# The last expert pair written out, and the first retention products moved next to the residual sums

### What does this kernel compute?

```python
x = first_block(...)                      # ends with the experts and a norm
x = second_block(x, ...)                  # begins with the retention mixer

def first_block(...):
    ...
    u = rmsnorm(h, norm_ffn_g[l]).reshape(b * t, d)
    h = h + hier_moe(u, ...)              # 32 experts, 2 per token, 1024 -> 512 -> 1024
    return rmsnorm(h, norm_final_g)[:, N_META:]

def expert_block(args):
    xe, e = args
    hid = jax.nn.silu(xe @ w1[e]) * (xe @ w3[e])
    return hid @ w2[e]

def second_block(x, meta, ...):
    h = jnp.concatenate([zeros, meta, x], axis=1)
    hn = rmsnorm_2(h, norm_mix_g[0])
    h = h + retention_mixer(hn, ...)      # proj = hn @ w_in; q, k rotated; ...
```

### What does the change do?

The last expert pair is taken out of the loop on TensorE, ScalarE and VectorE and written out without its dispatch. Inside it, ScalarE makes the high part of slab 14 in four pieces, into a region of its own (`WHX`), and VectorE the first two remainders. Slab 14 comes in four transfers, and slab 15 is requested during that pair. The residual sums, the splits of the activations, and the products of units 0 and 1 are interleaved block by block; units 2 and 3 follow. Slab 15's remainder is made in four pieces around the first rotation. The sums over the meta tokens' squares move from TensorE to GpSimd. Products whose result is not used (`keep_busy`) stand at four places of the routing and at one after the last pair.

```diff
-            slab(N_FIRST)
+            for q in range(4):
+                c = slice(1024 * q, 1024 * q + 1024)
+                load(RAWX[:, c], a["ret_qk"][0][:, c], raw_first[q])
             load(rot[:], a["rot_mla"], tab2_in)
             load(cosw[:], a["cos_ret"], tab2_in)
             load(sinw[:], a["sin_ret"], tab2_in)
+            sp.wait_ge(xht_done, items + 1)
+            slab(N_FIRST + 1)
 
...
+            def keep_busy(bank, n):
+
+                for _ in range(n):
+                    pe.matmul(bank[:, 0:P], ones[:], ones[:], start=True, stop=True, skip_group_check=True)
 
...
+            keep_busy(sbank(0), 2)
             pe.wait_ge(rt_m, 1)
...
+            keep_busy(sbank(0), 1)
             pe.wait_ge(rt_m, 2)
...
+            keep_busy(sbank(0), 3)
             pe.wait_ge(rt_m, 3)
...
+            keep_busy(sbank(0), 10)
             pe.wait_ge(perm_done, 2)
             pe.wait_ge(rank_free, 1)
             dispatch(True)
...
+            def expert_pair(i, final=False):
 
                 pe.wait_ge(xw_done, i + 2)
                 hidden(i, 0)
-                pe.wait_ge(perm_done, i + 4)
-                dispatch()
+                if not final:
+                    pe.wait_ge(perm_done, i + 4)
+                    dispatch()
                 hidden(i, 1)
...
-            with pe.Fori(4, items, 2) as i:
+            with pe.Fori(4, last, 2) as i:
                 expert_pair(i)
+            expert_pair(last, True)
             pe.nop().then_inc(moe_hidden, 1)
 
-            pe.wait_ge(msq_done, 1)
-            pe.wait_ge(sq_done, 17)
-            for k in range(KB):
-                pe.matmul(sbank(1)[:, 0:META], ones[:], MSQ[:, k, :], start=(k == 0), stop=(k == KB - 1))
-
-            def first_units(us, ks):
-
-                wh, wl = WH[N_FIRST % 2], wl_of(N_FIRST)
-                for k in ks:
-                    pe.wait_ge(nhi_done, 8 + k + 1)
-                    pe.wait_ge(nlo_done, 8 + k + 1)
-                    for u in us:
-                        if k == 0:
-                            if u < 3:
-                                pe.wait_ge(lo_piece, 12 + u + 1)
-                            else:
-                                slab_ready(N_FIRST)
-                        c = (u * KB + k) * P
-                        for j, (w, x) in enumerate(((wh, UH), (wh, UL), (wl, UH))):
-                            mm = pe.matmul(gbank(UNIT0["rqk"] + u)[:, 0:T], w[:, c:c + P], x[:, k, :],
-                                           start=(k == 0 and j == 0), stop=(k == KB - 1 and j == 2))
-                        if k == KB - 1:
-                            mm.then_inc(unit_done, 1)
+            pe.wait_ge(xm_done, 3)
+            pe.wait_ge(xye_done, last + 4)
+            pe.matmul(sbank(1)[:, 0:META], ones[:], MSQ[:, 0, :], start=True, stop=True)
+            keep_busy(sbank(2), 10)
+
+            def first_units(us, k):
+
+                wh, wl = wh_of(N_FIRST), wl_of(N_FIRST)
+                pe.wait_ge(nhi_done, 8 + k + 1)
+                pe.wait_ge(nlo_done, 8 + k + 1)
+                for u in us:
+                    c = (u * KB + k) * P
+                    for j, (w, x) in enumerate(((wh, UH), (wh, UL), (wl, UH))):
+                        mm = pe.matmul(gbank(UNIT0["rqk"] + u)[:, 0:T], w[:, c:c + P], x[:, k, :],
+                                       start=(k == 0 and j == 0), stop=(k == KB - 1 and j == 2))
+                    if k == KB - 1:
+                        mm.then_inc(unit_done, 1)
 
             def both_norms(k):
 
@@ -1101,26 +1115,26 @@
 
             pe.wait_ge(g2_done, 2)
             n = N_FIRST
-            for u in range(4):
-                bank_free(UNIT0["rqk"] + u)
-            both_norms(0)
-            first_units((0, 1), range(0, 1))
-            both_norms(1)
-            first_units((0, 1), range(1, 2))
-            both_norms(2)
-            first_units((0, 1), range(2, 3))
-            both_norms(3)
-            first_units((0, 1), range(3, 4))
-            both_norms(4)
-            first_units((2, 3), range(0, 4))
-            for k in range(5, KB):
+            pe.wait_ge(moe_out, 4)
+            pe.wait_ge(lo_piece, 14)
+            for k in range(KB):
+                first_units((0, 1), k)
                 both_norms(k)
-            first_units(range(4), range(4, KB))
-            total(8, NACC1, sbank(2), META)
+            pe.wait_ge(moe_out, 8)
+            slab_ready(n)
+            for k in range(KB):
+                first_units((2, 3), k)
             for h in range(1, RH):
-                slab_ready(n + h)
+                if h > 1:
+                    slab_ready(n + h)
                 for u in range(4):
+                    if h == 1 and u < 3:
+                        pe.wait_ge(lo_piece, 15 + u + 1)
+                    elif h == 1:
+                        slab_ready(n + h)
                     product(UNIT0["rqk"] + 4 * h + u, n + h, 8 * u, KB, *U)
+                    if h == 1 and u == 0:
+                        total(8, NACC1, sbank(2), META)
                 if h == 1:
                     scale_columns(rs_done, 1)
             n = FIRST_SLAB["ret_v"]
...
 
-                if q == 0:
+                if n == N_FIRST:
+                    act.wait_ge(raw_first[q], 16 * 2)
+                elif q == 0:
                     act.wait_ge(raw_full[n % 3], loads(n))
                     act.wait_ge(unit_done, SLAB_UNITS[n - 2])
                 w = SLABS[n][1] * P // 4
                 c = slice(w * q, w * q + w)
-                act.activation(WH[n % 2][:, c], raw(n)[:, c], ACT.Copy)\
+                act.activation(wh_of(n)[:, c], raw(n)[:, c], ACT.Copy)\
                     .then_inc(hi_piece if q < 3 else hi_done, 1)
 
             def squares(dst, src, nb=1):
...
-            with act.Fori(4, items, 2) as i:
+            act.wait_ge(xm_done, 2)
+            act.activation(UH[:, :, 0:META], XM[:], ACT.Copy).then_inc(meta_hi, 1)
+            with act.Fori(4, last, 2) as i:
                 expert_pair(i)
-
+            gate(last, 0)
+            gate(last, 1)
+            turned(last, 0)
+            outputs(last, 0)
+            turned(last, 1)
             hi_part(N_FIRST, 0)
-            act.wait_ge(xm_done, 2)
-            act.activation(UH[:, :, 0:META], XM[:], ACT.Copy)
+            hi_part(N_FIRST, 1)
+            outputs(last, 1)
+            hi_part(N_FIRST, 2)
+            hi_part(N_FIRST, 3)
+
             for m in range(KB):
                 act.wait_ge(moe_out, m + 1)
                 act.activation(UH[:, m, META:], H[:, m, META:], ACT.Copy, scale=GFG[:, m:m + 1]).then_inc(nhi_done, 1)
                 act.activation(SQ3[:, m, META:], H[:, m, META:], ACT.Square).then_inc(sq_done, 1)
-                if m in (0, 2, 3):
-                    hi_part(N_FIRST, 1 + max(0, m - 1))
-            hi(N_FIRST + 1)
+            for q in range(4):
+                hi_part(N_FIRST + 1, q)
             norms[0] += 1
...
 
             expert_pair(2)
-            with dve.Fori(4, items, 2) as i:
+            dve.wait_ge(meta_hi, 1)
+            dve.tensor_tensor(UL[:, :, 0:META], XM[:], UH[:, :, 0:META].bitcast(F32), ALU.subtract)
+            with dve.Fori(4, last, 2) as i:
                 expert_pair(i)
-            dve.wait_ge(xc_done, items + 2)
+            weights(last, 0)
+            weights(last, 1)
+            gated(last, 0)
+            gated(last, 1)
+            lo_part(N_FIRST, 0)
+            lo_part(N_FIRST, 1)
+            dve.wait_ge(xc_done, last + 4)
+
             def split_of_sum(m):
 
                 dve.wait_ge(nhi_done, 8 + m + 1)
-                if m == 0:
-                    dve.tensor_tensor(UL[:, :, 0:META], XM[:], UH[:, :, 0:META].bitcast(F32), ALU.subtract)
                 dve.scalar_tensor_tensor(out=UL[:, m, META:], in0=H[:, m, META:], scalar=GFG[:, m:m + 1],
                                          in1=UH[:, m, META:].bitcast(F32), op0=ALU.mult, op1=ALU.subtract)\
                     .then_inc(nlo_done, 1)
 
-            for m in range(8):
+            def add_experts(m):
+
                 dve.tensor_tensor(H[:, m, META:], gbank(m // 2)[:, SEQ * (m % 2):SEQ * (m % 2) + SEQ],
                                   H[:, m, META:], ALU.add).then_inc(moe_out, 1)
+
+            for i in range(4):
+                add_experts(i)
+            for i in range(4, 8):
+                split_of_sum(i - 4)
+                add_experts(i)
             dve.wait_ge(moe_out, 8)
             freeing(dve.nop(), 5)
-            lo_part(N_FIRST, 0)
-            split_of_sum(0)
-            lo_part(N_FIRST, 1)
-            for m in range(1, 4):
-                split_of_sum(m)
+            for i in range(4, 8):
+                split_of_sum(i)
             lo_part(N_FIRST, 2)
             lo_part(N_FIRST, 3)
-            for m in range(4, 8):
-                split_of_sum(m)
+            lo_part(N_FIRST + 1, 0)
             inverse()
             dve.wait_ge(tab2_in, 48)
```

(53 more changed lines are left out.)

### Where does the old version spend its time?

How to read it: one execution, slowest core, us unless ns; L and a number is a source line. 1 busy time by engine, 2 the same in 40 slices (tenths; PEclk the granted TensorE clock), 3 DMA queues, 4 the chain that set the end, 5 groups by cost and what they waited for, 6 DMA issues and landing times.

```text
span 1555.1 us, 27615 instructions
## 1 busy us (share of the span) xinstructions
PE 1388.3 (89%) x11858; PEld 1167.3 (75%) x11858; DVE 720.4 (46%) x1208; ACT 527.0 (34%) x813; POOL 210.8 (14%) x173
## 2 busy tenths in 40 slices
PE   7999899897677677677999989999999999999997
PEld 7998568664344344344887979999999876899997
DVE  5365665421111121122764665555556564565644
ACT  6346453110000010012334444444345433544442
POOL 5132002100000000001000023211224200101123
PEclk9999899699888889887999999999999999999999
DMA  9332118989999999999435241454355321445340
GB/s 360 138 149 70 68 55 354 378 373 427 430 428 429 428 429 428 429 428 379 187 147 192 109 176 55 163 196 166 112 214 188 139 109 55 163 166 212 121 180 28
DMA packets 32422, 360.01 MB, mean 231 GB/s; under 512 B 5328, under 2 KB 8400, under 8 KB 10192
## 3 DMA queue, kind: packets, MB, share of 16 engines
q1 hardware_dynamic: 32336, 358.76, 57.6%
HBM read 357.70 MB, written 1.05 MB: 231 GB/s over the span
## 4 chain that ended last, share of the span: by engine, by line
PE 70%; DMA 18%; DVE 4%; ACT 3%; issue 2%; SPq 1%; POOL 1%; DVEq 0%; ACTq 0%
PE PS L541 42%; DMA expert_w<-in_w 18%; PE PS L554 5%; PE PS L995 4%; PE PS L589 3%; PE PS L1016 3%; PE PS L960 1%; DVE wl L1936 1%; SPq L395 1%; PE PS L1175 1%; PE PS L837 1%; PE PS L572 1%; PE PS L1369 1%; ACT wh L1428 1%; PE PS L694 1%
## 5 line engine op out<-in xcount | busy, mean ns | idle before, releaser
L1936 DVE TENSOR_TENSOR wl<-raw,wh 128x4096 fp32r<-128x4096 f32 (+2 forms) x67 | 272.0, 4059 | 207.4 <-ACT wh L1428 207.4
L1428 ACT ACTIVATE wh<-raw 128x4096 fp32r<-128x4096 f32 (+2 forms) x67 | 223.1, 3330 | 117.3 <-PE PS L541 111.8
L541 PE MATMUL PS<-UH,wh 128*128 128x272 f32 (+1 forms) x840 | 244.5, 291 | 14.0 <-DVE wl L1992 10.6
L541 PE MATMUL PS<-UH,wl 128*128 128x272 f32 (+1 forms) x840 | 241.5, 288 | 0.0
L541 PE MATMUL PS<-UL,wh 128*128 128x272 f32 (+1 forms) x840 | 241.0, 287 | 0.0
L995 PE MATMUL PS<-expert_w,XW 128*32 128x256 f32 x2048 | 159.1, 467 | 89.3 <-DMA expert_w<-in_w 89.0
L995 PEld LDWEIGHTS PS<-expert_w,XW 128*32 128x32 f32 x2048 | 71.1, 129 | 165.2 <-DMA expert_w<-in_w 109.3
L541 PEld LDWEIGHTS PS<-UH,wh 128*128 128x128 f32 x840 | 159.1, 189 | 15.3 <-DVE wl L1992 10.6
L541 PEld LDWEIGHTS PS<-UL,wh 128*128 128x128 f32 x840 | 159.5, 190 | 0.4
L541 PEld LDWEIGHTS PS<-UH,wl 128*128 128x128 f32 x840 | 159.2, 190 | 0.0
L2300 DVE TENSOR_TENSOR SG<-PS,SG 128x128 f32<-128x128 f32 x32 | 9.3, 292 | 274.0 <-ACT SG L1695 274.0
(11 more groups left out here) (522 smaller groups left out, 3011.1 us busy)
## 6 DMA issues: line engine op xcount, KB each, us to landing
expert_w<-in_w SPq DMA_DIRECT2D x96, 2048.0 KB, 20.4
raw<-in_up SPq DMA_DIRECT2D x22, 2048.0 KB, 8.4
raw<-in_down SPq DMA_DIRECT2D x16, 1408.0 KB, 6.0
raw<-in_ret_v SPq DMA_DIRECT2D x4, 2048.0 KB, 8.7
raw<-in_ret_gate SPq DMA_DIRECT2D x4, 2048.0 KB, 8.4
raw<-in_ret_o SPq DMA_DIRECT2D x4, 2048.0 KB, 9.4
raw<-in_ret_qk SPq DMA_DIRECT2D x3, 2048.0 KB, 8.6
raw<-in_w_in_ga SPq DMA_DIRECT2D x2, 2048.0 KB, 8.4
```

What stands on the lines that cost most here:

```text
L541: mm = pe.matmul(gbank(g)[:, c0:T], w[:, c:c + P], x(k)[:, c0:], start=(k == 0 and j == 0), stop=(k == nk - 1 and j == 2))
L1428: act.activation(WH[n % 2][:, 0:w], raw(n)[:, 0:w], ACT.Copy).then_inc(hi_done, 1)
L1936: dve.tensor_tensor(wl_of(n)[:, 0:w], raw(n)[:, 0:w], WH[n % 2][:, 0:w].bitcast(F32), ALU.subtract).then_inc(lo_done, 1)
```

### How fast was the old version?

| | before |
|---|---|
| time, median of 3 (lowest to highest) | 1558.58 us (1558.41 to 1560.11) |
| profiled execution, its time | 1556.98 us |
| profiled execution, its span | 1555.1 us |
| TensorE matmul busy | 1388.3 us, 89% |
| VectorE / ScalarE / GpSimd busy | 720.4 / 527.0 / 210.8 us |
| chain that ended last | PE 70%, DMA 18%, DVE 4%, ACT 3%, issue 2% |
| mean granted TensorE clock | 0.945 of full |
| DMA | 360.01 MB, 231 GB/s over the span |

### What was expected?

Transfers were taken to bound the experts, TensorE everything from slab 15 on. Seam 10.9 us less, 0.5 given back, routing 1 gained: 11.4 us less, 1547.2 us, range 1542.5 to 1552.0.

### Faster or slower?

Change in run time: -1.1%.

The changed kernel takes 1540.62 us (median of 4, 1540.28 to 1542.55) against 1558.68 us before (median of 4, 1558.41 to 1560.11). The ratio is 0.9885 with a 95% interval of 0.9868 to 0.9902, so 15.3 to 20.6 us less. The profiled executions lie nearer to each other: 1542.55 us (span 1540.7) against 1556.98 (span 1555.1), 14.4 us apart, because the one of before is faster than the four timed beside the changed kernel, and the one of after the slowest of its four.

The account below looks back on a forecast made before the run.

Parts of the forecast that it names:

- The stretch after the last pair: Seam after the last expert pair: 17.5 us instead of 28.4, 10.9 less; VectorE's rotations and late pieces may return 0.5.
- That it reaches the end: From slab 15 on: TensorE is the bound and transfers have room, so the seam's 10.9 us gain reaches the end.
- The routing: First dispatch, 7.06 us at low clock: fillers give up to 3 us or cost 2; 1 us gained was counted.
- The last pair: Last expert pair written out of the loop: the prediction counted no gain for this by itself.
- The rival: Half-clock fillers delay the first dispatch, ScalarE holds up the last expert's output, seam clock low: about 1562 us; slower 0.03.

### Why was the prediction right about the direction and too small?

The forecast was 11.4 us less, 1547.2 us; measured were 18.1 us less, 1540.62 us, below the range of 1542.5 to 1552.0. **The main cause of the gain is the work after the last expert pair**, where VectorE's and ScalarE's steps were taken out of TensorE's way. From the last pair's products to slab 16's first product the trace took 41.6 us before the change (43.0 with only the last pair written out, 42.7 with only the routing fillers added) and 31.5 us after it.

- **The stretch after the last pair (forecast: 10.9 us less, with 0.5 given back): right.** The traces show 10.1 us less, and 11.2 to 11.5 against the two kernels that have the old order there. Its terms came out too: 2.5 us until the first product, 12 of products and 3 of norm sums were forecast, and the trace has 2.7, 12.0 and 3.4. Its parts were measured in turn. With slab 15 split in one piece again the stretch was 5.2 us longer and the kernel took 1544.87 us: 4.31 us of remainder and the rotation behind it kept TensorE waiting, and then its clock fell to 0.58 for 4 us. With slab 14's first split moved back behind the pair it was 1.9 us longer (1543.77 us). Without the ten fillers there it was 1.1 us longer (1545.23 us), because the clock fell to 0.57 for 4 us. These sum to 8.2 us, if they add up, which no run shows; the rest was not run alone, and the interleaving of sums, splits and products is the main part that is left.
- **That it reaches the end: right.** With the routing fillers left out, and the last pair written out in both, the kernels with the old and the new order after the pair took 1557.84 and 1543.43 us, so 14.4 us less. The stretch holds 11.5 of that; 2.7 us of the rest are in the two traces behind slab 16's first product, where both kernels run the same instructions.
- **The routing ("I count 1 us gained"): the term that was mis-sized.** The forecast set a gain of up to 3 us, if the fillers hold the clock, against a cost of 2 us, if they only stand before the dispatch, and took 1. The upper figure is what was measured. Leaving the 16 fillers out cost 2.8 us (1543.43 us), and adding them alone to the kernel before won 3.1 us (1555.08 us, interval 0.8 to 4.5). The fillers did run at the low clock at first, and they did delay the first dispatch, which began 16.7 us after the norm sum ahead of the routing instead of 12.7, but the clock was at 1.00 when it started: 3.53 us instead of 7.06, and 7.11 instead of 8.53 for the hidden products behind it. What changed behind it is when the next weight transfers go out. The weight transfer that waits for the second expert's output products was issued 45.9 to 47.0 us after that norm sum in the three traces without the fillers and after 42.7 to 42.8 us in four of the five with them; from there on the experts are mostly bound by the landing of their weights, and the wait for the last weights ends earlier in these four by about as much (counted from the norm sum, 454.0 to 455.5 us without and 450.7 to 451.9 with; the timed runs differ by 2.8 and 3.1). The changed kernel's own trace is the fifth, with 45.9 and 454.0 us: a poor execution of it.
- **The last pair (forecast: nothing of its own): right.** Written out alone the kernel took 1557.84 us against 1558.5, a difference that the interval doesn't tell from none.
- **The rival (fillers at half clock and a held-up output, 1562 us): not seen.** The last output copy waited about 0.2 us behind slab 14's pieces, and in this trace the clock was 1.00 from 714 to 760 us.

The measured terms sum to about 11 + 3 = 14 us of 18.1 (interval 15.3 to 20.6). The other 1 to 7 us aren't settled, and with the routing at 3 us the forecast would still have come to 1545.2 us, 4.6 above the measured time. A candidate is seen in the traces, outside the changed code: some 785 us from slab 16's first product to the end are worked by the same instructions in all eight kernels, and took 783.3 to 787.5 us. One source is a dip of the clock near 1240 us. Eighteen products there in the chain of the changed kernel and, the same products, of the kernel before, and busy time of the changed kernel:

```profile
1244.46 4.14 PE PS L550 x18
```

```profile
1260.76 2.33 PE PS L541 x18
```

```profile
1240.00:1244.00 4.00, 2.97 (x8) 1.59 (x8) 3.25 (x10) 0.51 (x2) 0.00 (x0) 0.72 0.00 0
1244.00:1248.00 4.00, 4.00 (x19) 3.61 (x18) 1.73 (x4) 0.61 (x2) 0.00 (x0) 0.50 0.02 4
```

The 18 products that take 2.33 us at a clock of 1.00 took 4.14 at 0.50. This dip is in four of the eight traces: the changed kernel, the changed kernel without the fillers after the pair, and the two variants of the kernel before, but not in the trace of before itself. In three of these four the whole way to the end took 787.3 to 787.5 us, in the four traces without the dip 783.3 to 784.8. So the trace of before, from which the forecast reckoned, was a rather good execution of it, and the trace of the changed kernel a poor one. Whether the change also makes such dips rarer can't be told from eight traces. The Trainium skill ("TensorE: Matmul & The Clock Gate", section "What's actually happening") says that the number of products that run at the low clock before it rises varies between runs of the same kernel. The 18 products above fit that, at 4.14 and 2.33 us, though here each trace is of another variant of the kernel.

The step of the forecast that failed was thus the routing term, priced at 1 us where the fillers were worth about 3: it took a later first dispatch for a loss, and the runs show the weight transfers going out 3 us earlier in spite of it. That is 2 of the 6.7 us by which the forecast fell short. The rest belongs to no term of it, and its cause stays open; what the traces show is that stretches without any change move by 3 to 4 us from one trace to the next, so a sum that is read from one execution of before, as this one was, can be off by that much from the start.

### What carries over to other kernels?

At a seam between stages, look for the steps of the slower engines that the first products don't need, move those under the wait that is there anyway, and cut the rest so that TensorE needs a quarter and not the whole. A gap costs twice, once as a wait and once as the low clock behind it: a stand of 3 to 4 us cost 5.2 us here. Products without use in front of a stage that feeds the transfers can pay, because what stands there sets when the next transfers go out (about 3 us earlier here); whether they do is read from several executions, not from one.

### What did the runs show that was not expected?

- Fillers that start at the low clock still paid: ten of them took 3.33 us, and the dispatch behind them ran at 1.00 (3.53 us; in the kernel before with the routing fillers alone 4.57 and 3.70).
- The clock's state at one and the same place differs from trace to trace. The last hidden products, behind a wait for weights (idle for 1.25 to 1.5 us just before), took 1.93 us in one trace and 3.62 to 3.64 in the seven others.
- Executions of one kernel spread by up to 10.7 us (1552.32 to 1563.0 in ten executions of the kernel before with the last pair written out), while the four of the changed kernel lie within 2.3 us.
